# Token tile 0 and half of tile 1 multiplied in plain fp32 with the unsplit weights

## What was changed

Tile 0 (all eight blocks of its contraction) and the upper four blocks of tile 1 are multiplied in plain fp32: the transposed tokens with the raw weight words (`hg_values_plain`), before those are overwritten by their low parts. The half splits of tile 0 and of tile 1's upper half, which only `feature_job` needs, are made beside tiles 5 to 7 (`LATE_HALVES`), from pages of their own (`H_HT`). The identity and the columns of the first gain and bias come as one constant by one transfer; before, gain and bias came as rows by two transfers and were transposed. The warm-up products and the order of the splits change too.

```diff
+LATE_HALVES = (0, 1, 3)
+T_X, T_HT, H_HT = A_T, (A_T + 5 * D, A_T + 6 * D), (A_HG + 3 * HALF, A_HG + 6 * HALF)
...
+        begin = sb("begin", [P, P + 2 * KD], F32)
+        ident, cols0 = begin[:, 0:P], begin[:, P:]
...
+        def turned_page(t):
+
+            return H_HT[t] if t < 2 else T_HT[t % 2]
...
-            sp.dma_start(ident[:, :], c_ident).then_inc(ident_in, 16)
-            sp.dma_start(rows0[0:KD, :], ln0_g.rearrange("(k q) -> k q", q=P)).then_inc(cols0_in, 16)
-            sp.dma_start(rows0[KD:2 * KD, :], ln0_b.rearrange("(k q) -> k q", q=P)).then_inc(cols0_in, 16)
+            sp.dma_start(begin[:, :], c_begin).then_inc(begin_in, 16)
...
             pe.wait_ge(const_set, 4)
-            keep_warm(5)
-            pe.wait_ge(ident_in, 16)
-            pe.wait_ge(cols0_in, 32)
-            turn(bank[0][:, 0:2 * KD], rows0[:, :], ident[0:2 * KD, 0:2 * KD]).then_inc(cols0_turned, 1)
-            keep_warm(1)
+            keep_warm(18)
+            pe.wait_ge(begin_in, 16)
             for ready, turned, ks in ((first_z, first_turned, range(0, 4)), (z_ready, z_turned, range(4, KD))):
                 pe.wait_ge(ready, 1)
                 for k in ks:
                     ins = turn(pair[2][:, k * P:(k + 1) * P], F(x_page(0) + k * P, P), ident[:, :])
                 ins.then_inc(turned, 1)
-            keep_warm(4)
+            keep_warm(2)
+
+            def hg_values_plain(t, ks):
+
+                for k in ks:
+                    w, slot = W["hi"] + k // 4, SLOTS[W["hi"] + k // 4][0]
+                    ins = mm(bank[t], F(turned_page(t) + k * P, P), F(w_lo_at(w) + k % 4 * HALF, HALF), start=k == 0,
+                             stop=k == KD - 1)
+                    if k == KD - 1:
+                        ins.then_inc(v_done, 1)
+                if (t, ks) in ((0, (0, 1)), (0, (2, 3)), (1, (4, 5))):
+                    ins.then_inc(raw_used, 1)
 
             def hg_values(t, ks):
                 for k in ks:
                     w = W["hi"] + k // 4
                     if k % 4 == 0:
-                        pe.wait_ge(h_lo, 2 * t + 1 + k // 4)
-                    if t == 0 and k % 4 == 0:
+                        pe.wait_ge(h_lo, 1 if t == 1 else 2 * (t - 1) + k // 4)
+                    if (t, k) in ((1, 0), (2, 4)):
                         pe.wait_ge(half_lo, w + 1)
-                    elif t == 0 and k % 4 == 2:
+                    elif (t, k) in ((1, 2), (2, 6)):
                         have(w)
                     ins = three(bank[t % 4], x_tile(A_XH, t, k), x_tile(A_XL, t, k), w_part(w, k % 4, False, all_cols),
                                 w_part(w, k % 4, True, all_cols), k == 0, k == KD - 1)
@@ -558,20 +567,33 @@
                             ins.then_inc(w_used, 2)
 
             lower, upper = range(0, 4), range(4, KD)
-            hg_values(0, lower)
+            pe.wait_ge(first_h, 1)
+            pe.wait_ge(half_landed[0], 16)
+            hg_values_plain(0, (0, 1))
+            keep_warm(6)
+            pe.wait_ge(h_ready, 1)
+            pe.wait_ge(w_landed[SLOTS[0][0]], 16)
+            hg_values_plain(0, (2, 3))
             turn_tokens(1)
-            hg_values(0, upper)
+            pe.wait_ge(h_ready, 2)
+            pe.wait_ge(half_landed[1], 16)
+            hg_values_plain(0, (4, 5))
+            pe.wait_ge(w_landed[SLOTS[1][0]], 16)
+            hg_values_plain(0, (6, 7))
             hg_values(1, lower)
             turn_tokens(2)
-            hg_values(1, upper)
+            pe.wait_ge(h_ready, 4)
+            hg_values_plain(1, (4, 5))
+            hg_values_plain(1, (6, 7))
             hg_values(2, lower)
             turn_tokens(3)
             hg_values(2, upper)
-            turn_tokens(4)
             for t in range(3, TT):
                 if t >= 4:
                     pe.wait_ge(v_out, t - 3)
                 hg_values(t, lower)
+                if t == 3:
+                    turn_tokens(4)
                 hg_values(t, upper)
...
             pe.wait_ge(v_out, TT)
+            pe.wait_ge(late_lo, 3)
...
-            act.wait_ge(cols0_turned, 1)
-            nc.scalar.copy(cols0[:, :], bank[0][:, 0:2 * KD]).then_inc(cols0_ready, 1)
-            act.wait_ge(cols0_ready, 1)
+            act.wait_ge(begin_in, 16)
 
             def affine(t, hf):
-                if hf == 0 and t >= 2:
-                    act.wait_ge(h_lo, 2 * (t - 1))
+                if hf == 0 and t >= 4:
+                    act.wait_ge(h_lo, 2 * (t - 3) + 1)
                 for k in range(4 * hf, 4 * hf + 4):
-                    ins = A(F(T_HT[t % 2] + k * P, P), pair[2 + t % 2][:, k * P:(k + 1) * P], ACT.Identity,
+                    ins = A(F(turned_page(t) + k * P, P), pair[2 + t % 2][:, k * P:(k + 1) * P], ACT.Identity,
                             scale=cols0[:, k:k + 1], bias=cols0[:, KD + k:KD + k + 1])
+                    if (t, k) == (0, 1):
+                        ins.then_inc(first_h, 1)
                 ins.then_inc(h_ready, 1)
 
             def half_high(w, hf):
@@ -950,27 +973,29 @@
 
             act.wait_ge(first_turned, 1)
             affine(0, 0)
-            half_high(0, 0)
             act.wait_ge(z_turned, 1)
             affine(0, 1)
+            half_high(0, 0)
+            rstd_estimate(1)
             half_high(0, 1)
-            rstd_estimate(1)
-            half_high(1, 0)
-            half_high(1, 1)
             act.wait_ge(z_turned, 2)
             affine(1, 0)
             affine(1, 1)
             rstd_estimate(2)
+            half_high(1, 0)
+            half_high(1, 1)
             act.wait_ge(z_turned, 3)
             affine(2, 0)
             rstd_estimate(3)
             affine(2, 1)
             hg_values_out(0)
             for t in range(3, TT):
-                if t + 1 < TT:
+                if 3 < t < OWN:
                     rstd_estimate(t + 1)
                 act.wait_ge(z_turned, t + 1)
                 affine(t, 0)
+                if t == 3:
+                    rstd_estimate(4)
                 affine(t, 1)
...
             def half_low(w, hf):
                 n = piece_words(w) // 2
+                if (w, hf) == (1, 1):
+                    dve.wait_ge(v_done, 2)
+                else:
+                    dve.wait_ge(raw_used, 2 * w + hf + 1)
                 dve.wait_ge(w_hi if hf else half_hi, w + 1)
                 V.tensor_tensor(R(w_lo_at(w) + hf * n, n), F(w_lo_at(w) + hf * n, n),
                                 R(w_hi_at(w) + hf * n, n).bitcast(F32), ALU.subtract).then_inc(
@@ -1264,36 +1293,38 @@
 
             def tokens_split(t, hf):
                 xh, xl = R(A_XH + t * D + hf * HALF, HALF), R(A_XL + t * D + hf * HALF, HALF)
-                done = 2 * t + 1 + hf
-                dve.wait_ge(h_ready, done)
-                V.tensor_copy(xh, F(T_HT[t % 2] + hf * HALF, HALF)).then_inc(h_hi, 1)
-                dve.wait_ge(h_hi, done)
-                V.tensor_tensor(xl, F(T_HT[t % 2] + hf * HALF, HALF), xh.bitcast(F32), ALU.subtract).then_inc(h_lo, 1)
-
-            tokens_stats(0)
-            tokens_norm(0)
-            tokens_split(0, 0)
+                h = F(turned_page(t) + hf * HALF, HALF)
+                dve.wait_ge(h_ready, 2 * t + 1 + hf)
+                then(V.tensor_copy(xh, h))
+                V.tensor_tensor(xl, h, xh.bitcast(F32), ALU.subtract).then_inc(
+                    late_lo if 2 * t + hf in LATE_HALVES else h_lo, 1)
+
+            for t in range(2):
+                tokens_stats(t)
+                tokens_norm(t)
             half_low(0, 0)
-            tokens_stats(1)
-            tokens_split(0, 1)
             half_low(0, 1)
-            tokens_norm(1)
-            half_low(1, 0)
-            half_low(1, 1)
+            tokens_split(1, 0)
             tokens_stats(2)
-            tokens_split(1, 0)
             tokens_norm(2)
-            tokens_split(1, 1)
             tokens_stats(3)
             tokens_split(2, 0)
             tokens_norm(3)
+            half_low(1, 0)
             tokens_split(2, 1)
-            for t in range(3, TT):
+            half_low(1, 1)
+            tokens_stats(4)
+            tokens_split(3, 0)
+            tokens_norm(4)
+            tokens_split(3, 1)
+            for t in range(4, TT):
                 if t + 1 < TT:
                     tokens_stats(t + 1)
                     tokens_norm(t + 1)
                 tokens_split(t, 0)
                 tokens_split(t, 1)
+                if t >= 5:
+                    tokens_split(*divmod(LATE_HALVES[t - 5], 2))
             weights_low(2, 3)
...
-        "c_ident": np.eye(P, dtype=np.float32),
+        "c_begin": np.ascontiguousarray(np.concatenate(
+            [np.eye(P, dtype=np.float32), ln0_g.reshape(KD, P).T, ln0_b.reshape(KD, P).T], axis=1)),
...
```

More of the change, by code:

```diff
@@ L140 @@
 STRETCHES = [A_XH, A_XL, A_RING, A_V, A_T, A_OWNH, ARENA]
-T_X, T_HT = A_T, (A_T + 5 * D, A_T + 6 * D)
+LATE_HALVES = (0, 1, 3)
+T_X, T_HT, H_HT = A_T, (A_T + 5 * D, A_T + 6 * D), (A_HG + 3 * HALF, A_HG + 6 * HALF)
```

(23 more changed lines are left out.)

## What the kernel has to compute

```python
def layer_norm(x, g, b):
    mu = jnp.mean(xf, axis=-1, keepdims=True)
    var = jnp.mean(jnp.square(xf - mu), axis=-1, keepdims=True)
    y = (xf - mu) * lax.rsqrt(var + LN_EPS)
    return (y * g + b)
...
    h = layer_norm(x, ln0_g, ln0_b)
    for i in range(DEPTH):
        proj = jnp.einsum('bsd,dn->bsn', h, w_in[i])
        (hg_q, hg_f, hg_i, hg_g, fx_q, fx_k, fx_v, fx_f, gate_a, gate_b) = jnp.split(proj, split_at, axis=-1)
        y_a = hgrn2_branch(hg_q, hg_f, hg_i, hg_g, lb, hg_norm_g[i])
        y_b = fox_branch(fx_q, fx_k, fx_v, fx_f, fox_fb[i])
...
```

## Baseline

| | us |
|---|---|
| median of 3 runs | 451.95 |
| lowest and highest run | 449.97, 462.98 |
| the profiled execution's own time | 452.18 |
| its span on the slowest core (3) | 450.4 |
| TensorE busy | 423.4 (94%) |
| VectorE busy | 327.5 (73%) |
| ScalarE busy | 246.9 (55%) |

### Profiler output for the unedited kernel

One profiled execution on the slowest core, in us unless ns is written; L12 is line 12 of the kernel. 1 busy time (PEld: TensorE's weight loads), 2 busy tenths in 40 slices (PEclk: granted clock), 3 DMA queues, 4 the chain that ended last, 5 costly groups with the idle time before them and its releaser, 6 DMA issues.

```text
span 450.4 us, 5608 instructions; the slowest of 8 cores (446.0 to 450.4 us)
## 1 busy us (share of the span) xinstructions
PE 423.4 (94%) x2243; PEld 357.3 (79%) x2243; DVE 327.5 (73%) x417; ACT 246.9 (55%) x304; POOL 13.6 (3%) x15
## 2 busy tenths in 40 slices
PE   6899999998998999999999898998889999999992
PEld 5678887887888999988888787977677888888882
DVE  3877870577898273259601997997999999999775
ACT  4546670634574350355501759762757788786550
POOL 0000000330000000030000000000000000000000
PEclk9999999999999999999999999999999999999997
DMA  7988007000390830067000999996799999999921
GB/s 184 308 250 244 1 0 177 11 0 1 66 281 30 159 126 1 1 131 243 1 0 5 224 326 342 332 335 180 224 280 323 322 325 311 311 329 301 335 98 47
DMA packets 41114, 80.70 MB, mean 179 GB/s; under 512 B 3560, under 2 KB 3960, under 8 KB 41088
## 3 DMA queue, kind: packets, MB, share of 16 engines
q1 hardware_dynamic: 40128, 78.77, 58.6%
q10 hardware_dynamic: 960, 1.57, 1.2%
HBM read 78.24 MB, written 0.52 MB: 175 GB/s over the span
## 4 chain that ended last, share of the span: by engine, by line
PE 70%; DVE 18%; DMA 5%; ACT 4%; issue 2%; ACTq 0%; SPq 0%; DVEq 0%
PE pair L479 60%; DVE fast L1211 7%; DMA plain<-in_w_in 4%; DVE plain L1340 2%; PE pair L756 2%; PE pair L522 2%; PE pair L637 1%; PE pair L749 1%; PE pair L865 1%; DMA plain<-in_x 1%; PE pair L591 1%; DVE plain L1345 1%; DVE plain L1244 1%; ACT plain L1010 1%; DVE plain L1234 1%
## 5 line engine op out<-in xcount | busy, mean ns | idle before, releaser
L479 PE MATMUL pair<-fast 128*128 128x512 f32 (+2 forms) x1656 | 357.2, 372 | 8.0 <-DVE fast L1211 3.2
L479 PEld LDWEIGHTS pair<-fast 128*128 128x128 f32 x1656 | 284.6, 190 | 64.4 <-issue 3.5
L1211 DVE TENSOR_TENSOR fast<-plain,fast 128x2048 fp32r<-128x2048 f32 (+1 forms) x65 | 148.0, 2295 | 13.0 <-ACT fast L911 12.8
L911 ACT CAST fast<-plain 128x2048 fp32r<-128x2048 f32 (+1 forms) x65 | 123.7, 1913 | 32.1 <-PE pair L479 17.8
L942 ACT ACTIVATE plain<-pair,cols 128x128 f32<-128x128 f32 x64 | 23.5, 467 | 9.5 <-PE pair L522 7.4
L1475 DVE CAST fast<-fast 64x512 fp32r<-64x512 f32 x4 | 1.7, 422 | 23.4 <-PE pair L479 23.3
L1107 ACT COPY plain<-pair 128x1024 f32<-128x1024 f32 x4 | 4.1, 1016 | 23.3 <-PE pair L479 23.2
L756 PEld LDWEIGHTS pair<-plain 128*128 128x128 f32 x128 | 15.5, 191 | 0.6
L916 ACT ACTIVATE rstd<-mv,eps 128x1 f32<-128x1 f32 x10 | 3.0, 302 | 23.2 <-DVE mv L1228 13.1
L1328 DVE TENSOR_SCALAR plain<-plain,omlb,lb 128x1024 f32<-128x1024 f32 x4 | 3.2, 811 | 16.9 <-ACT plain L922 16.9
L756 PE MATMUL pair<-plain 128*128 128x64 f32 x128 | 15.1, 271 | 0.0
(11 more groups left out here) (175 smaller groups left out, 363.2 us busy)
## 6 DMA issues: line engine op xcount, KB each, us to landing
plain<-in_w_ff SPq DMA_DIRECT2D x32, 1024.0 KB, 17.4
plain<-in_w_in SPq DMA_DIRECT2D x18, 1024.0 KB, 12.3
plain<-in_w_o SPq DMA_DIRECT2D x4, 1024.0 KB, 17.7
plain<-in_w_pg SPq DMA_DIRECT2D x4, 1024.0 KB, 18.6
plain<-in_x SPq DMA_DIRECT2D x7, 512.0 KB, 13.0
plain<-in_w_in SPq DMA_DIRECT2D x2, 1040.0 KB, 10.3
plain<-in_w_in SPq DMA_DIRECT2D x4, 512.0 KB, 9.9
plain<-in_w_a SPq DMA_DIRECT2D x2, 1024.0 KB, 20.7
```

The costliest lines, as they stand in the source:

```text
L479: ins = mm(o, stationary, moving, start=first and i == 0, stop=last and i == 2)
L911: nc.scalar.copy(R(w_hi_at(w), n), F(w_lo_at(w), n)).then_inc(w_hi, 1)
L1211: V.tensor_tensor(R(w_lo_at(w), n), F(w_lo_at(w), n), R(w_hi_at(w), n).bitcast(F32), ALU.subtract).then_inc(w_lo_dve, 1)
```

## Measured

| | kernel before | changed kernel |
|---|---|---|
| first comparison, median | 453.34 us (5 executions) | 460.75 us (5 executions) |
| profiled execution: span of the slowest core | 450.4 | 458.2 |
| profiled execution: span of the fastest core | 446.0 | 443.2 |

The account below looks back on a forecast made before the run. The tensor engine bounds the changed stage: 7.2 + 6.5 + 34.7 + transposes under 8.1 make 56 us, from 9.5 to 65.5, with waits 66 to 66.5. Then 451.95 - 3 = 448.9 us, range 445.8 to 452.2.

Parts of the forecast that it names:

- the gain, once made, is only handed on: After the stage of the values: work is chained to the tensor engine, so most of 3 us reaches the end, 448.9 us.
- The strongest way to the slower side: Start: warm-up until 10.3 us, low rate through plain products, up to 2.0 us each; near 457 us; over 2% slower: 0.03.
- The gain itself: Stage of the values: tile 0 starts about 9.5 us, stage ends at 66 to 66.5, some 2.5 to 3 us sooner.
- The price of a plain product: Tiles 0 and 1: 0.9 us taken, at most 1.0, against 0.73 for three split ones; twelve add about 2 us.

## Review

### Why the prediction was wrong

The prediction forecast 448.9 us: the stage of the values ending some 3 us sooner, and most of that reaching the end.

- **The main cause of the miss is the granted clock of the feed-forward, not the work of the changed stage.** In the first comparison the changed kernel took 460.75 us, and in every execution at least one pair of cores had a mean clock of about 0.95 or less. In the profiled one the fallen cores ran the feed-forward at 0.81 from about 343 us to the end of the products. There a product of 512 columns began every 0.263 us in place of 0.231, and the last 360 products took 98.0 us in place of 85.8. A fallen core ended at 456 to 458 us, one at full clock at 443 to 445. That is some 13 us, more than four times the gain.
- **The step that failed: that the gain, once made, is only handed on.** The prediction chained all later work to the tensor engine and took 3 us off 451.95, a median of three executions. It had no term for a lower clock in the later products, though one of those three had taken 462.98 us. The price of 13 us on the slowest core outweighs the 3 us that it forecast.
- **The runs do not bear out that the change brings this fall.** On a later chip where single pairs fall in the same place, the kernel before fell in every execution as well (35 of its 52 pairs, 15 of 24 of the changed kernel). On two others cores 0 to 3 of both kernels fell in every execution, and all pairs in every traced one. On all three the changed kernel had the lower median, with the executions above 470 us left out: on the two others a ratio of 0.9965 (0.9946 to 0.9983, by drawing the executions anew) and of 0.9968 (0.9937 to 0.9984), on the chip of single pairs of 0.9925 (0.9892 to 0.9951). Each gain is under 1%, and on the chip of the 0.9968 two sets of executions of the same kernel differed by 1.1 us, against 1.4 between the two kernels.
- **What the ratio of 1.0186 compares.** Of the five executions of the kernel before, three took 450 to 453 us, two of them among the three runs in the table before; the one that was profiled, at 452.18 us, had all cores at a mean clock of 0.986 or more. All those of the changed kernel had fallen pairs. The other two of the kernel before took 462.62 and 462.98 us, more than the 460.0 to 461.0 of four of the five changed ones; their clocks are not on record. No later chip ran either kernel at full clock throughout. Whether the change raises the chance of a fall on a chip like the first is therefore open; so is what makes one chip fall and another not.
- **The strongest way to the slower side was named wrongly.** It had the first products at the low rate of the start, behind a warm-up lasting until 10.3 us. In fact the warm-up's 36 records (18 products) took 5.8 us, not 9, and plain products ran at the full rate from 9.16 us.
- **The gain itself was sized rightly.** The stage ended 3.25 us sooner (the median start of its last copy went from 67.92 to 64.67 us), and 2.4 us sooner on the chip where single pairs fall (67.55 to 65.13). The forecast said 2.5 to 3, though its own end times of 66 to 66.5 us lie 2.3 to 2.8 before 68.84. At the same clock the gain reaches the end: on that chip, cores at a mean clock above 0.98 ended at a median of 444.45 us in the changed kernel against 447.15 in the kernel before, cores between 0.93 and 0.96 at 457.6 against 460.65.
- **The price of a plain product was nearly right.** Its two records begin 0.43 us apart, so a product costs 0.86 us; 0.9 was taken. Three split ones take 0.72 (24 in 5.79 us).
- **Neither the long warm-up alone nor the rest of the change alone made the kernel faster.** On one chip where all pairs fall, the kernel before with only the warm-up lengthened took 461.28 us beside 461.25: its products ran at nearly twice the rate and then waited 1.89 us in place of 0.60 for the split of the weights. The changed kernel with only the warm-up cut took 461.73 us, although its stage ended almost as early, at a median of 66.2 us against 65.8 with the long one; the kernel before with the long warm-up stood at 68.0. With both it took 459.6 us. By the median of cores 0 to 3 the steps are smaller: 458.2 us before, 457.7 with the warm-up cut, 457.2 with all of the change. So the stage was moved by what was changed besides the warm-up; the plain products, the later splits and the single transfer of the constants were not taken apart.
- **A part of the gain is given back where a chip throttles all pairs.** There the changed stage meets a spell of 0.81 from about 20 to 35 us on cores 0 to 3, which the kernel before has not. On the other such chip the stage of these cores ended at a median of 66.5 us against 67.5, 1.0 us sooner; that of cores 4 to 7, whose spell lasted 5 us, ended 2.5 us sooner. Over all executions there, cores 0 to 3 ended at a median of 456.75 us against 457.95, a gain of 1.2 us.

The Trainium skill's page "TensorE: Matmul & The Clock Gate", section "Seeing it yourself", states a peak-current limit that "takes the whole die to K/N = 13/16 (2.4 GHz × 13/16 = **1.95 GHz**)". The level agrees with the 0.81 of these rows, which lies between the two levels of 1.2 and 2.4 GHz that the clock otherwise takes. The extent differs: on the chip where single pairs fall, cores 0 and 1 were at a mean of 0.94 while cores 2 and 3 of the same die were at 0.995 and 0.987, so here it is the pair and not the die. On one of the chips where all pairs fall, cores 0 to 3 of the kernel before all fell at 86.1 to 86.5 us, each on its own time, which is nearer to the whole die. That it is a limit of the current, no run here can show.

### What to carry to other kernels

Before an 8-core time is read as the price of a change, set the cores side by side by their granted clock, and compare cores at the same one: the slowest core reports the clock of the worst pair. A gain of 3 us in a stage needs the kernel before to be run beside it on the same chip, or a fall of the clock somewhere else hides it: here a price of 13 us. And an engine that ran at half its rate ahead of a wait cost nothing here; look at what ends the wait before speeding it up.

### What the runs showed of the hardware that was not expected

- Pairs of cores fell together. In the profiled execution after, cores 0 and 1 fell at 342.2 and 342.0 us, cores 6 and 7 at 343.9 and 343.7, each on the core's own time.
- One and the same program met the fall in two shapes: on one chip once, in the feed-forward, from about 345 us to the last product; on two others in repeated spells, on cores 0 to 3 of some 15 us and more, from about 20 us on in the changed kernel and 86 us on in the kernel before.
- A granted clock of 0.81 made the products 14% slower (0.263 us from start to start in place of 0.231), not the 23% that the share by itself would give.
- The clock that the profile showed for the first stretch was not that of the products: for core 3 of the kernel before it gives 1.00 from 5 to 20 us, where six products took 2.90 us, twice their later time. The distance of the products tells the rate.
